# Transfers of the first two tiles: more places, another order of write-backs and of mixer weights

**Profile.** How to read it: one execution, slowest core, us unless ns; L and a number is a source line. 1 busy time by engine, 2 the same in 40 slices (tenths; PEclk the granted TensorE clock), 3 DMA queues, 4 the chain that set the end, 5 groups by cost and what they waited for, 6 DMA issues and landing times.

```text
span 3138.4 us, 46461 instructions; the slowest of 8 cores (3115.6 to 3138.4 us)
## 1 busy us (share of the span) xinstructions
PE 2820.7 (90%) x12760; PEld 1276.6 (41%) x12760; DVE 1531.1 (49%) x2265; ACT 1836.8 (59%) x2998; POOL 276.3 (9%) x399
## 2 busy tenths in 40 slices
PE   7889899999999898855698999999899999999997
PEld 3334344444444343321343444444344444444443
DVE  4235556555555545475255644536425425425442
ACT  3235666665666665563756547377486587588321
POOL 1001112020202021203000000000000000000000
PEclk9999999999999999977899999999999999999998
DMA  9994657566665766423253553724624524423664
GB/s 174 203 250 141 191 164 204 157 188 175 174 183 160 193 179 181 128 91 115 67 181 97 168 182 117 220 91 142 196 81 144 178 78 139 157 71 102 203 207 147
DMA packets 176978, 488.13 MB, mean 156 GB/s; under 512 B 22808, under 2 KB 23320, under 8 KB 175768
## 3 DMA queue, kind: packets, MB, share of 16 engines
q1 hardware_dynamic: 154992, 401.19, 40.4%
q0 software_dynamic: 21744, 83.97, 13.0%
HBM read 438.48 MB, written 108.27 MB: 174 GB/s over the span
## 4 chain that ended last, share of the span: by engine, by line
PE 57%; DVE 12%; DMA 10%; ACT 9%; issue 7%; SPq 2%; POOL 1%; DVEq 0%; ACTq 0%; POOLq 0%
PE ps L1002 17%; PE ps L1017 17%; PE ps L973 7%; PE ps L982 7%; PE ps L1027 5%; PE ps L1080 3%; DVE AR L1493 2%; DMA AR<-gu 2%; DMA AR<-dn 2%; DVE AR L1646 2%; ACT L1327 1%; DVE AR L1496 1%; DMA AR<-h 1%; DMA AR<-gu2b 1%; ACT AR L1327 1%
## 5 line engine op out<-in xcount | busy, mean ns | idle before, releaser
L1002 PE MATMUL ps<-AR 128*128 128x512 bf16 x5632 | 1357.0, 384 | 113.9 <-ACT AR L1327 39.9
L1002 PEld LDWEIGHTS ps<-AR 128*128 128x128 bf16 x5632 | 549.6, 99 | 787.9 <-issue 180.4
L1017 PE MATMUL ps<-AR 128*128 128x512 bf16 x2816 | 730.1, 383 | 16.6 <-DMA AR<-dn 11.4
L1192 ACT ACTIVATE AR<-ps 128x512 bf16<-128x512 f32 (+3 forms) x1152 | 624.6, 565 | 195.2 <-PE ps L973 155.4
L973 PE MATMUL ps<-AR 96*128 96x512 bf16 (+4 forms) x1152 | 425.3, 369 | 65.8 <-ACT AR L1192 53.5
L982 PE MATMUL ps<-AR 128*96 128x512 bf16 (+3 forms) x1152 | 425.3, 370 | 4.1 <-DVE AR L1649 3.8
L1017 PEld LDWEIGHTS ps<-AR 128*128 128x128 bf16 x2816 | 275.6, 98 | 335.8 <-issue 35.3
L1713 DVE SCALAR_TENSOR_TENSOR AR<-AR,ps 128x512 f32<-128x512 f32 x176 | 120.6, 685 | 409.9 <-ACT AR L1389 408.8
L1670 DVE TENSOR_TENSOR AR<-AR,ps 128x512 bf16<-128x512 f32 x176 | 120.5, 685 | 386.7 <-ACT AR L1327 233.5
L1646 DVE RECIPROCAL AR<-ps 32x512 f32<-32x512 f32 x52 | 174.4, 3354 | 242.2 <-PE ps L982 241.4
L1154 ACT ACTIVATE AR<-ps 128x512 f32<-128x512 f32 x192 | 113.9, 593 | 213.0 <-PE ps L1080 106.2
(11 more groups left out here) (132 smaller groups left out, 2268.3 us busy)
## 6 DMA issues: line engine op xcount, KB each, us to landing
AR<-gu2b SPq DMA_DIRECT2D x176, 512.0 KB, 4.0
AR<-gu1b SPq DMA_DIRECT2D x132, 512.0 KB, 5.6
AR<-dn2b SPq DMA_DIRECT2D x128, 352.0 KB, 3.1
AR<-dn1b SPq DMA_DIRECT2D x112, 352.0 KB, 3.3
h<-AR SPq DMA_DIRECT2D x128, 256.0 KB, 4.1
AR<-h SPq DMA_DIRECT2D x128, 256.0 KB, 4.3
AR<-xT SPq DMA_DIRECT2D x120, 256.0 KB, 5.8
AR<-woutb SPq DMA_DIRECT2D x32, 512.0 KB, 4.4
```

The costliest lines, as they stand in the source:

```text
L1002: ins = e.matmul(ps, lhsT=Wv[:, o:o + 128], rhs=XN[kc], start=kc == 0, stop=kc == 7)
L1017: ins = e.matmul(ps, lhsT=Wv[:, o:o + 128], rhs=HID[j], start=j == 0, stop=j == 21)
L1192: e.activation(out=pt(a, t)[:, qlo:T], in_=ps[:, qlo:T], func=AF.Exp, scale=SCALE).then_inc(s_p, 1)
```

**Timings so far.**

| | before |
|---|---|
| three timed executions | 3139.98, 3507.34, 3521.62 us |
| profiled execution | 3140.03 us |
| its span, slowest core (core 7) | 3138.4 us |
| spans of the 8 cores | 3115.6 to 3138.4 us |
| TensorE busy | 2820.7 us (90%) |
| ScalarE busy | 1836.8 us (59%) |
| VectorE busy | 1531.1 us (49%) |
| TensorE busy from 120 to 140 us | 14.68 of 20 us |
| TensorE busy from 220 to 240 us | 5.80 of 20 us |

**Reference program.**

```python
def swiglu(x, w_gate, w_up, w_down):
    return (jax.nn.silu(x @ w_gate) * (x @ w_up)) @ w_down
...
def hybrid_mixer(h, positions, w_in, ...):
    proj = h @ w_in
    x_lru, gate, q_lat, kv_lat, k_rope_raw = jnp.split(proj, cuts, axis=-1)
    y_lru = rg_lru(causal_depthwise_conv(x_lru, conv_w, conv_b), ...) * jax.nn.gelu(gate)
    y_mla = mla(q_lat, kv_lat, k_rope_raw, positions, q_a_norm, w_q_b, kv_a_norm, w_kv_b)
    return jnp.concatenate([y_lru, y_mla], axis=-1) @ w_out
...
    f = swiglu(rms_norm(h, g_ffn1_pre[l]), w_ffn1_gate[l], w_ffn1_up[l], w_ffn1_down[l])
    h = h + 0.5 * rms_norm(f, g_ffn1_post[l])
    m = hybrid_mixer(rms_norm(h, g_mix_pre[l]), positions, w_in[l], ...)
    h = h + rms_norm(m, g_mix_post[l])
    f = swiglu(rms_norm(h, g_ffn2_pre[l]), w_ffn2_gate[l], w_ffn2_up[l], w_ffn2_down[l])
    h = h + 0.5 * rms_norm(f, g_ffn2_post[l])
```

**Modification.** Four things change. The down blocks of tile 0 pass through seven places instead of five; the two new ones lie in the output buffer HF, so two down outputs wait for their stores, and two of the four rope tables move within HF. The write-backs of the gate/up blocks go out in another order, two in each of slots 0 to 3 of tile 1 and one in each of slots 4 to 17, instead of four in each of slots 0 to 5, with six semaphores instead of eleven. The mixer's weights come in seven loads (slots 1, 8, 14, 18, 20, 22, 25 of tile 1), each behind the one before, instead of four (slots 1, 6, 9, 11), and each unit of TensorE waits for its own. The first tile's input is issued by SyncE and ScalarE, four chunks each, the vectors behind it.

```diff
-WRITE_BACK = (0, 1, 2, 3, 8, 9, 5, 6, 7, 11, 12, 13, 15, 10, 4, 14, 16, 17, 18, 19, 20, 21)
+WRITE_BACK = (0, 8, 9, 11, 12, 13, 15, 5, 6, 7, 18, 19, 20, 21, 10, 1, 4, 14, 16, 17, 2, 3)
+DOWN_SLOT = (0, 1, 2, 3, 4, 5, 6, 0, 1, 2, 3, 4, 0, 1, 2, 3)
+MIXER_WEIGHTS = {1: ("lat", 0), 8: ("lru", 0), 14: ("q", 0), 18: ("lru", 1), 20: ("kv", 0), 22: ("lru", 2), 25: ("lru", 3)}
...
+def write_backs(s):
+
+    return WRITE_BACK[2 * s:2 * s + 2] if s < 4 else WRITE_BACK[s + 4:s + 5] if s < 18 else ()
...
-        DOWN0 = [b16(o, 1408) for o in (97792, 99200, 100608, 102016, 30720)]
+        DOWN0 = [b16(o, 1408) for o in (97792, 99200, 100608, 102016, 30720, 19456, 20864)]
...
-        ROPE_X = [f32(o, T) for o in (77312, 79360, 19456, 21504)]
+        ROPE_X = [f32(o, T) for o in (77312, 79360, 15360, 17408)]
...
+        def down_written(k):
+
+            return d_wd[DOWN_SLOT[k]], 16 * (written_before(k) + 1)
...
                 def store_gate_up(k):
                     e.wait_ge(d_w0[k % 8], 16 * (k // 8 + 1))
                     p = WRITE_BACK.index(k)
-                    if p >= 11:
-                        e.wait_ge(d_wg[p % 11], 16)
-                    e.dma_start(out=gu1b[k, :, :], in_=HOME[k]).then_inc(d_wg[p % 11], 16)
+                    if p >= 6:
+                        e.wait_ge(d_wg[p % 6], 16 * (p // 6))
+                    e.dma_start(out=gu1b[k, :, :], in_=HOME[k]).then_inc(d_wg[p % 6], 16)
...
+                for c in range(0, 8, 2):
+                    load_input(0, c)
                 e.dma_start(out=VEC[:], in_=vecs[:, :]).then_inc(d_vec, 16)
-                for c in range(8):
-                    load_input(0, c)
...
-                        if n == 1 and s < 6:
-                            for k in WRITE_BACK[4 * s:4 * s + 4]:
+                        if n == 1:
+                            for k in write_backs(s):
                                 store_gate_up(k)
...
-                        if j >= 5:
-                            e.wait_ge(d_wd[j % 5], 16 * (j // 5))
-                            e.wait_ge(s_dn, j - 4)
-                        e.dma_start(out=DOWN0[j % 5], in_=half(dn1, j)).then_inc(d_w0[k % 8], 16)
+                        if j >= 7:
+                            e.wait_ge(*down_written(slot_owner(j)))
+                            e.wait_ge(s_dn, slot_owner(j) + 1)
+                        e.dma_start(out=DOWN0[DOWN_SLOT[j]], in_=half(dn1, j)).then_inc(d_w0[k % 8], 16)
...
-                        if n == 1 and s in (1, 6, 9, 11):
-                            e.wait_ge(s_u, 22 * n + s)
...
+                        if n == 1 and s in MIXER_WEIGHTS:
+                            kind, c = MIXER_WEIGHTS[s]
+                            e.wait_ge(s_u, 22 * n + min(s, 22))
+                            if s > 1:
+                                e.wait_ge(d_pw, 16 * WEIGHT_ORDER.index((kind, c)))
...
-                        if n == 1 and s == 18:
-                            e.wait_ge(d_pw, 64)
-                            e.wait_ge(d_bd, 16)
...
+                        if i == 0 and (kind in ("p", "qp", "kp", "br") and c == 0 or kind == "wx"):
+                            first_weights({"p": "lat", "qp": "q", "kp": "kv", "wx": "lru"}.get(kind, kind), c)
...
-                        if n == 0 and c in (4, 6):
-                            e.wait_ge(d_tb[c // 2], 32)
+                        if n == 0 and c in (0, 2):
+                            e.wait_ge(d_tb[2 + c // 2], 32)
+                        if n == 0 and c in (4, 5):
+                            e.wait_ge(*down_written(c + 1))
...
+                for c in range(1, 8, 2):
+                    e.dma_start(out=HI[c], in_=x3[:, c, 0:T]).then_inc(d_hi[c], 16)
```

More of the change, by code:

```diff
@@ L43, with written_before, slot_owner @@
 LAG = 3
-WRITE_BACK = (0, 1, 2, 3, 8, 9, 5, 6, 7, 11, 12, 13, 15, 10, 4, 14, 16, 17, 18, 19, 20, 21)
+WRITE_BACK = (0, 8, 9, 11, 12, 13, 15, 5, 6, 7, 18, 19, 20, 21, 10, 1, 4, 14, 16, 17, 2, 3)
+DOWN_SLOT = (0, 1, 2, 3, 4, 5, 6, 0, 1, 2, 3, 4, 0, 1, 2, 3)
+MIXER_WEIGHTS = {1: ("lat", 0), 8: ("lru", 0), 14: ("q", 0), 18: ("lru", 1), 20: ("kv", 0), 22: ("lru", 2), 25: ("lru", 3)}
+WEIGHT_ORDER = [MIXER_WEIGHTS[s] for s in sorted(MIXER_WEIGHTS)]
+def written_before(k):
+    return sum(DOWN_SLOT[j] == DOWN_SLOT[k] for j in range(k))
+def slot_owner(k):
+    return max(j for j in range(k) if DOWN_SLOT[j] == DOWN_SLOT[k])
+def write_backs(s):
+    return WRITE_BACK[2 * s:2 * s + 2] if s < 4 else WRITE_BACK[s + 4:s + 5] if s < 18 else ()
 def pairs_before(a):
@@ L385, in build @@
         GL = chunks32(83456, 2)
-        ROPE_X = [f32(o, T) for o in (77312, 79360, 19456, 21504)]
-        ROPE_K = [f32(o, T) for o in (78336, 80384, 20480, 22528)]
+        ROPE_X = [f32(o, T) for o in (77312, 79360, 15360, 17408)]
+        ROPE_K = [f32(o, T) for o in (78336, 80384, 16384, 18432)]
         WQ = b16(85504, 3072)
@@ L435, in build @@
         d_w0 = sems("d_wa", 8)
-        d_wg = sems("d_wg", 11)
-        d_wd = sems("d_wd", 5)
+        d_wg = sems("d_wg", 6)
+        d_wd = sems("d_wd", 7)
         d_w = sems("d_w", 4)
@@ L563, in written_back @@
             p = WRITE_BACK.index(k)
-            return d_wg[p % 11], 16 * (p // 11 + 1)
+            return d_wg[p % 6], 16 * (p // 6 + 1)
+        def down_written(k):
+            return d_wd[DOWN_SLOT[k]], 16 * (written_before(k) + 1)
         def half(w, k):
@@ L635, in store_gate_up @@
                     p = WRITE_BACK.index(k)
-                    if p >= 11:
-                        e.wait_ge(d_wg[p % 11], 16)
-                    e.dma_start(out=gu1b[k, :, :], in_=HOME[k]).then_inc(d_wg[p % 11], 16)
+                    if p >= 6:
+                        e.wait_ge(d_wg[p % 6], 16 * (p // 6))
+                    e.dma_start(out=gu1b[k, :, :], in_=HOME[k]).then_inc(d_wg[p % 6], 16)
                 def store_down(k):
                     e.wait_ge(d_w0[(22 + k) % 8], 16 * ((22 + k) // 8 + 1))
-                    e.dma_start(out=half(dn1b, k), in_=DOWN0[k % 5]).then_inc(d_wd[k % 5], 16)
+                    e.dma_start(out=half(dn1b, k), in_=DOWN0[DOWN_SLOT[k]]).then_inc(d_wd[DOWN_SLOT[k]], 16)
                 def load_blocks(upto):
@@ L655, in load_blocks @@
                         if n == 1:
-                            e.wait_ge(d_wd[k % 5], 16 * (k // 5 + 1))
+                            e.wait_ge(*down_written(k))
                         if n == 2 and kind == "gu":
@@ L885, in _ @@
                             first_part(i, v)
-                        if n == 1 and s in (1, 6, 9, 11):
-                            e.wait_ge(s_u, 22 * n + s)
-                            if s == 6:
-                                for k in range(4):
-                                    e.wait_ge(*written_back(k))
[L891 to L897, removed]
+                        if n == 1 and s in MIXER_WEIGHTS:
[3 more added lines that the diff above has]
+                                e.wait_ge(d_pw, 16 * WEIGHT_ORDER.index((kind, c)))
+                            if kind == "lru":
+                                e.wait_ge(*written_back(c))
+                                e.dma_start(out=WLRU[:, 2048 * c:2048 * c + 2048], in_=wlru[:, 2048 * c:2048 * c + 2048]).then_inc(d_pw, 16)
+                            elif kind == "lat":
+                                e.dma_start(out=WLAT, in_=wlat[:, :]).then_inc(d_pw, 16)
+                            elif kind == "q":
+                                for k in range(5, 7):
+                                    e.wait_ge(*written_back(k))
+                                e.wait_ge(*written_back(7))
+                                e.dma_start(out=WQ, in_=wqb[:, :]).then_inc(d_pw, 16)
+                            else:
+                                e.dma_start(out=WKV, in_=wkvb[:, :]).then_inc(d_pw, 16)
+                        if n == 1 and s == 10:
+                            e.dma_start(out=BD[:], in_=bdw[:, :]).then_inc(d_bd, 16)
                         if n == NT - 1 and s == 14:
@@ L946, in wait_block @@
                         e.wait_ge(d_w0[k0 % 8], 16 * (k0 // 8 + 1))
-                        return HOME[k] if kind == "gu" else DOWN0[k % 5]
+                        return HOME[k] if kind == "gu" else DOWN0[DOWN_SLOT[k]]
                     q = BLOCK[b]
@@ L1028, in project, with first_weights @@
                     ins.then_inc(done, 1)
+                def first_weights(kind, c):
+                    if kind == "br":
+                        e.wait_ge(d_bd, 16)
+                    else:
+                        e.wait_ge(d_pw, 16 * (WEIGHT_ORDER.index((kind, c)) + 1))
                 def units(i, keys):
@@ L1673, in _ @@
                         if n == 1 and s == 12:
-                            for k in range(5):
-                                e.wait_ge(d_wd[k], 64 if k == 0 else 48)
+                            for k in range(7, 16):
+                                e.wait_ge(*down_written(k))
```

**Forecast.** TensorE was taken to bound most of the kernel, with full DMA engines in tile 0's down projection. The terms summed as 3140.0 - 15 - 3 - 1 + 1 = 3122 us, range 3106 to 3142.

**After the run.** The kernel needs nearly the same time, 0.46% less.

The changed kernel's time is 0.9954 of before's, 95% interval 0.9936 to 0.9972: some 14 us of 3140. The profiled execution took 3129.3 us, where before's took 3140.03.

The account below looks back on a forecast made before the run.

Parts of the forecast that it names:

- The stop in tile 1 and the slower matmuls behind it: Tile 1, before tile 2's input projections: spreading write-backs lets inputs go out on time, taking off 14.2 + 2.3 = 16.5 us.
- 1.5 given back: Tile 1: 1.5 us returned because spread write-backs and later mixer weights still share the DMA engines with stores and input loads.
- The seven places: Tile 0's down projection: DMA engines are full, two more places only let two loads start early, 3 us of 15.
- Input from two engines: First tile's input: issuing from two engines halves 4.80 us of issue, at most 2.4 us, counted as 1.
- The 1 us against it, for the rope tables: Tile 0: the first down outputs now wait for the rope tables to be stored, costing 1 us.
- The way to the other side: Recurrent columns: chained mixer weights come late, TensorE stands some 10 us at each of two or three; about 3150 us.

**Why the prediction was right, and where its reason fell short.**

Predicted were 3122 us, 18 less than 3140, with a range of 3106 to 3142; measured was a ratio of 0.9954, some 14 us less, at 3115 to 3131 us. The main cause of the gain is that TensorE no longer stops in tile 1 for the inputs of tile 2: 14.4 us of standing in the mean of the cores before, none after, and 16.0 us less from the start of tile 1 to its first input projections (84.2 to 68.2 us), out of 20.0 us gained by tile 2.

Term by term:

- The stop in tile 1 and the slower matmuls behind it, sized at 16.5 us less 1.5 given back, so 15: 16.0 measured. The slower matmuls were part of it, as forecast: before, core 7's granted clock was 0.66 in the 20 us in which TensorE was busy for 5.80, and the 24 matmuls behind the stop took 7.67 us; 24 matmuls of the same shape in the same place took 5.34 after.
- The seven places, sized at 3 us of the 15 lost in tile 0's down projection, because the DMA engines are full there: 50.8 to 47.8 us between the two profiles, and 47.6 with the places alone. Over four kernels with them and four without the means differ by 1.7 us, so 3 was at the upper edge. The 15 were read on core 7, whose down projection took 54.7 us; in the mean of the cores it took 50.8, so some 11 were lost.
- Input from two engines, 1 us: the first gate matmul starts at 21.2 us instead of 22.1. Over the three profiles with two engines the mean is 21.4, over the five with one 22.0: 0.6 us. The 1 us against it, for the rope tables, was not seen as a term of its own.
- The way to the other side, TensorE standing some 10 us for mixer weights loaded one behind another: it never stood for them. On none of the eight cores do its waits in the first 700 us after have such a row.

The reason given for the first term was that SyncE issues the 22 write-backs in one block and only then the inputs of tile 2. That is half of it. With only the write-backs spread, the stop fell from 14.4 to 0.1 us, and the mean of the cores' spans was 16.9 us below before's on the same chip (3129.5 to 3112.5): the order is enough. But the prediction took the length of the block as given and put the later mixer weights on the side of the costs, as sharing the DMA engines, within the 1.5 us given back. There it fell short. With the write-backs left in their block ahead of the inputs and only the mixer weights moved late, the block took 32.0 us instead of 52.7, the first input chunk was issued at 183.4 us instead of 207.1, the stop fell to 1.7 us, and the mean of the spans was 13.7 us below before's on the same chip (3122.8 to 3109.0). With the semaphore waits between the write-backs taken out the block took 50.0 us and the stop stayed, at 15.7. So the inputs were held by what the DMA engines had to move before them, the mixer weights on GpSimd's queue included. The change lightens that twice, and the second time has little left to win: 68.2 us for the stretch from tile 1's start to its projections with both, 68.2 with the spread alone, 70.4 with the late weights alone. That one term came out near its size although half of its cause was missing is in part luck: either half alone is worth nearly all of it.

A budget shows that the sum fits. The DMA queues before, core 7, 155 to 245 us (packets, MB, share of the 16 engines in those 90 us):

```profile
q1 hardware_dynamic: 5700, 16.33, 58.8%
q0 software_dynamic: 720, 5.24, 36.8%
```

q1 is SyncE's, plain copies: 52.9 us for 16.33 MB, 3.2 us a MB. q0 is GpSimd's, which loads float32 and stores bf16: 33.1 us for 5.24 MB, 6.3 us a MB, MB counted at the bf16 end. The 22 write-backs are 11.5 MB, an estimated 37 us; the mixer weights the 33 us of the row; eight stores and eight inputs are 4.2 MB, 14 us, the first of each 2 us. From 155.4 us, where the write-backs begin, that ends at an estimated 227 us with the first input chunk and at 239 with all eight. ScalarE's wait for its first chunk ended at 231.4 us, 10.4 us after TensorE had run dry at 221.0. Moved late, three loads of 512 KB for the recurrence and the one of 512 KB for keys and values, 2.1 MB, leave the stretch: an estimated 13 us, and the stop lost 12.7. Spread, five write-backs, 2.6 MB or 8.5 us, stand behind the last input; the earlier inputs also come one by one, so that ScalarE squares them between its SiLUs instead of standing 13.9 us for one. That the budget closes is an argument; that either part suffices is shown.

By the Trainium skill, page "DMA: Bandwidth & Descriptors", section "Queues, rings and completion order", each DMA engine goes round robin between the queues that have work for it. The trace fits that: GpSimd's and SyncE's queues have 36.8% and 58.8% of the engines in the same 90 us, and with GpSimd's loads moved late SyncE's block of issues was 20.7 us shorter. These shares are means over the stretch and do not show single turns.

The terms measured add up to 20.0 us by tile 2, and the time shows 14; where the rest goes is open. In the first profile after, 6.7 us are lost between tile 2 and the same place five tiles on, at 1141 us before (830.1 against 823.4), in a second profile of the same kernel only 1.8. Behind that place the mean core takes 1983.8 to 1986.5 us in every one of the eight profiles, whatever the kernel, so no more than that is lost there. On the chip on which both kernels ran with the span of every core on record, the means of the eight spans are 3122.8 us before, over six executions, and 3108.1 after, over four: 14.7 apart, as the ratio says, and the slowest core stands 9.8 us above that mean in both. Before was not profiled on that chip. Its mean there is 4.0 us below that of its profile, so its gain by tile 2 may have been smaller there; no run shows it. Why core 0 of the first profile after waited 27.9 us for weight blocks in those five tiles, and 19.1 in the second, stays open too.

**What to carry to other kernels.**

When an engine waits for a transfer that was issued late, add up what the DMA engines had to move before it, over all queues, with a load that converts from float32 counted at what its queue's row shows (here twice a plain copy for each bf16 MB). A long block of issues is a sign of that sum and not its cause: here it shrank from 52.7 to 32.0 us when loads on another queue were moved. Where the sum is the limit, taking out any part of it that is needed later will do, and a second such part gains little; taking out the semaphore waits between the issues gained nothing here. Judge a change of half a per cent on eight cores by the mean of the spans and by marks early in the trace, and only against runs on the same chip: the unchanged kernel's mean was 3129.5 us on one chip and 3122.8 on another, a difference of nearly half of what the change gains.

**What was unexpected of the hardware.**

An issue on SyncE's queue can itself last 10.65 us when the DMA engines are behind, with no write-back to wait for: 22 issues of 512 KB took 50.0 us in the mean of the cores after the waits between them had been taken out, 52.7 us with them, and 32.0 us with them when GpSimd's loads were moved late.

In each pair of neighbouring cores one starts its first gate matmul later. First gate matmul before, cores 0 to 7: 23.82 and 20.91, 23.73 and 20.46, 20.43 and 23.38, 21.35 and 22.98 us; after: 21.84 and 20.32, 19.37 and 22.34, 19.56 and 23.11, 23.22 and 19.61. The difference is 1.5 to 3.6 us, and the late one changes from run to run. By the Trainium skill, page "HBM Reference", section "Specifications (TRN2)", the two cores of a pair share the bandwidth of one HBM domain. These starts agree with that, though no run here had one core of a pair at rest.
